# A decoder block's opening stage: the third conditioning slab requested ahead of the key weights, its sums spread over four banks, the second slab's products interleaved with the square sums

### Which function is being tuned?

```python
mod = jax.nn.silu(c) @ w_ada[l] + b_ada[l]
shift1, scale1, gate1, shift2, scale2, gate2 = [m[:, None, :] for m in jnp.split(mod, 6, axis=-1)]
h = rms_norm(x, norm1_gain[l]) * (1.0 + scale1) + shift1
proj = h @ w_in[l]
...
x = x + gate1 * mix
x = x + gate2 * peer(rms_norm(x, norm2_gain[l]) * (1.0 + scale2) + shift2, ...)
```

### What does the change do?

SyncE asks for slab 2 directly behind `x`, ahead of the eight pieces of key weights. Slabs 0 to 3 sum in banks 4, 5, 2 and 3 (`ada_bank`), so no slab waits for a copy out of its bank. The eight products of slab 1 stand one behind each of the eight square sums, and `columns(0)` stands behind them. ScalarE copies row 0 ahead of the squares and row 1 ahead of the two roundings of the key weights (`split_hi`), where all four copies stood behind these; rows 2 and 3 stay behind them.

```diff
--- before.py
+++ after.py
@@ -161,6 +161,7 @@
     mean, newton = m.at("mean", [P, SEQ], 128), m.at("newton", [P, SEQ], 130)
     ht = m.at("ht", [P, 2, SEQ], 124)
     bank = m.bank
+    ada_bank = [bank[b] for b in (4, 5, 2, 3)]
     s_small, s_x, s_wada = m.sem("c_small"), m.sem("c_x"), [m.sem(f"c_wada{i}") for i in range(4)]
     s_iota, s_ident = m.sem("c_iota"), m.sem("c_ident")
     s_xt, s_xtc = m.sem("c_xt"), m.sem("c_xtc")
@@ -194,9 +195,9 @@
             row(par_row[:, 24:32], a["dn_dt_bias"])
             sp.dma_start(wada[0][:], wada_v[:, :, 0:512]).then_inc(s_wada[0], 16)
             sp.dma_start(x_nat[:], a["x"].rearrange("o (t p) d -> p (o t) d", p=P)).then_inc(s_x, 16)
+            sp.dma_start(wada[2][:], wada_v[:, :, 1024:1536]).then_inc(s_wada[2], 16)
             for u in range(2):
                 st.load(sp, 0, u, True, key_pieces(w_in, u))
-            sp.dma_start(wada[2][:], wada_v[:, :, 1024:1536]).then_inc(s_wada[2], 16)
             for u in range(2):
                 st.load(sp, 1, u, False, [(slice(0, SLAB), w_in[:, :, SLAB * u:SLAB * u + SLAB])])
 
@@ -226,14 +227,17 @@
             pe.transpose(bank[2][:, 0:72], rowsA[:], m.ident[0:72, 0:72])
             pe.transpose(bank[2][:, 128:227], rowsB[:], m.ident[0:99, 0:99])
             pe.matmul(bank[3][:, 0:32], m.ones[0:1, :], par_row[:], start=True, stop=True).then_inc(s_rows, 1)
+            def ada_chunk(j, n):
+                k = ADA_CHUNKS[n]
+                ins = pe.matmul(ada_bank[j][0:1, :], m.silu_c[:, k:k + 1], wada[j][:, k, :],
+                                start=(n == 0), stop=(n == KC - 1))
+                if n == KC - 1:
+                    ins.then_inc(s_ada, 1)
+
             def ada(j):
                 pe.wait_ge(s_wada[j], 16)
-                if j >= 2:
-                    pe.wait_ge(s_row, j - 1)
-                for n, k in enumerate(ADA_CHUNKS):
-                    last = pe.matmul(bank[4 + j % 2][0:1, :], m.silu_c[:, k:k + 1], wada[j][:, k, :],
-                                     start=(n == 0), stop=(n == KC - 1))
-                last.then_inc(s_ada, 1)
+                for n in range(KC):
+                    ada_chunk(j, n)
 
             def columns(j):
 
@@ -251,12 +255,14 @@
                 for t in range(NT):
                     last = pe.transpose(bank[k % 2][:, P * t:P * t + P], x_nat[:, t, P * k:P * k + P], m.ident[:])
                 last.then_inc(s_xt, 1)
+            pe.wait_ge(s_wada[1], 16)
             for k in range(KC):
                 pe.wait_ge(s_sq, k + 1)
                 last = pe.matmul(bank[6][:], m.ones[:], sq[:, k % 2, :], start=(k == 0), stop=(k == KC - 1))
                 last.then_inc(s_ms, 1)
-
-            for j in range(1, ADA_SLABS):
+                ada_chunk(1, k)
+            columns(0)
+            for j in range(2, ADA_SLABS):
                 ada(j)
                 columns(j - 1)
             columns(ADA_SLABS - 1)
@@ -278,6 +284,10 @@
                 act.dma_start(wada[j][:], wada_v[:, :, 512 * j:512 * j + 512]).then_inc(s_wada[j], 16)
             act.wait_ge(s_cols, 1)
             nc.scalar.activation(m.silu_c[:], m.colA[:, 0:KC], ACT.Silu).then_inc(s_sc, 1)
+            def row(j):
+                act.wait_ge(s_ada, j + 1)
+                nc.scalar.activation(ada_row[:, j, :], ada_bank[j][0:1, :], ACT.Copy).then_inc(s_row, 1)
+            row(0)
             for k in range(KC):
                 act.wait_ge(s_xtc, k + 1)
                 if k >= 2:
@@ -286,11 +296,11 @@
             act.dma_start(m.xT_dram, xT[:].rearrange("p k n -> p (k n)")).then_inc(s_xst, 16)
             act.wait_ge(s_msr, 1)
             nc.scalar.activation(rs[:], rs[:], ACT.Sqrt).then_inc(s_sqrt, 1)
+            row(1)
             for u in range(2):
                 st.split_hi(act, u, u, 64, True)
-            for j in range(ADA_SLABS):
-                act.wait_ge(s_ada, j + 1)
-                nc.scalar.activation(ada_row[:, j, :], bank[4 + j % 2][0:1, :], ACT.Copy).then_inc(s_row, 1)
+            for j in range(2, ADA_SLABS):
+                row(j)
             act.wait_ge(s_modc, 1)
             for k in range(KC):
                 act.wait_ge(s_ht, k + 1)
```

### Where does the old version spend its time?

The page is one execution under the profiler, slowest core; times in us unless marked ns, Lnnn a source line. Parts: engine busy times, 40 slices in busy tenths (PEclk is TensorE's granted clock), DMA queues, the critical chain, the costliest instruction groups (busy, mean ns, idle before and its releaser), DMA issues.

```text
span 2314.9 us, 35852 instructions
## 1 busy us (share of the span) xinstructions
PE 2231.1 (96%) x14109; PEld 1952.0 (84%) x14109; DVE 1680.0 (73%) x3265; ACT 910.7 (39%) x1592; POOL 714.2 (31%) x646
## 2 busy tenths in 40 slices
PE   6899998999999999999999999999999999999998
PEld 2687787889887779889999999888888888888887
DVE  4387775554455855259998998788888888878887
ACT  2334665223123425345555555333333333333332
POOL 0255773000000000026774334433333333333330
PEclk9999998999999999999999999999999999999999
DMA  8233341111113232234445568999899899899893
GB/s 292 88 103 111 119 128 46 29 29 33 46 53 109 86 125 81 91 120 135 130 143 165 191 219 295 362 325 324 316 322 320 317 324 321 315 345 323 315 326 119
DMA packets 224998, 442.36 MB, mean 191 GB/s; under 512 B 22423, under 2 KB 138304, under 8 KB 224576
## 3 DMA queue, kind: packets, MB, share of 16 engines
q1 hardware_dynamic: 177040, 270.19, 35.0%
q0 software_dynamic: 45568, 163.60, 20.0%
q10 hardware_dynamic: 2224, 6.29, 0.7%
HBM read 394.16 MB, written 45.88 MB: 190 GB/s over the span
## 4 chain that ended last, share of the span: by engine, by line
PE 46%; DVE 8%; ACT 1%; DMA 1%; issue 0%; SPq 0%; POOL 0%; ACTq 0%; POOLq 0%
PE bank L2096 22%; DVE hot_j L2338 5%; PE bank L1994 5%; PE bank L2082 4%; PE bank L2080 4%; PE bank L2081 4%; PE bank L2000 2%; PE bank L1964 2%; DVE hot_i L2333 2%; PE bank L1974 2%; PE bank L2016 1%; DMA u_raw<-in_peer_u_dram 1%; PE bank L2064 1%; DMA ug<-in_peer_u_dram,gidx 0%; DVE o_nat L2419 0%
## 5 line engine op out<-in xcount | busy, mean ns | idle before, releaser
L1926 POOL TENSOR_TENSOR ua_lo<-ua,ua_hi 128x512 fp32r<-128x512 f32 x128 | 193.9, 1533 | 389.1 <-ACT ua L2131 388.8
L1919 POOL DMA_INDIRECT ug<-in_peer_u_dram,gidx x128 | 146.1, 1142 | 335.1 <-DVE ug L2348 332.1
L2096 PE MATMUL bank<-vt_hi,wg_hi 128*128 128x512 f32 x768 | 246.2, 402 | 0.7 <-DVE wg_lo L2381 0.7
L2096 PE MATMUL bank<-vt_lo,wg_hi 128*128 128x512 f32 x768 | 237.8, 391 | 0.0
L2096 PE MATMUL bank<-vt_hi,wg_lo 128*128 128x512 f32 x768 | 237.5, 390 | 0.0
L2367 DVE TENSOR_TENSOR vt_lo<-vt_raw,vt_hi 128x1024 fp32r<-128x1024 f32 x128 | 156.4, 1222 | 101.5 <-ACT vt_hi L2217 101.5
L1948 POOL DMA_INDIRECT vg<-in_peer_v_dram,gidx x128 | 130.0, 1015 | 226.9 <-DVE g_acc L2363 217.2
L1994 PE MATMUL bank<-h_hi,ua_hi 128*128 128x384 f32 x512 | 177.4, 346 | 1.9 <-ACT ha L2144 1.9
L2080 PE MATMUL bank<-h_hi,uT_hi 128*128 128x384 f32 x512 | 177.6, 347 | 0.0
L2217 ACT ACTIVATE vt_hi<-vt_raw 128x1024 fp32r<-128x1024 f32 x128 | 135.1, 1055 | 96.7 <-PE bank L2096 95.2
L2233 ACT ACTIVATE wg_hi<-wt 128x384 fp32r<-128x384 f32 x127 | 66.9, 526 | 269.3 <-DVE wt L2377 269.3
(11 more groups left out here) (452 smaller groups left out, 5518.2 us busy)
## 6 DMA issues: line engine op xcount, KB each, us to landing
u_raw<-in_peer_u_dram SPq DMA_DIRECT2D x128, 512.0 KB
vt_raw<-in_peer_v_dram SPq DMA_DIRECT2D x128, 512.0 KB
gates<-g_stage SPq DMA_DIRECT2D x12, 2048.0 KB, 8.6
gate<-gates SPq DMA_DIRECT2D x32, 768.0 KB
pj_raw<-in_w_in_dram SPq DMA_DIRECT2D x16, 1024.0 KB, 5.4
ada_w<-in_w_ada_dram POOLq DMA_DIRECT2D x32, 512.0 KB, 4.6
hid_keep<-ha POOLq DMA_DIRECT2D x64, 192.0 KB, 4.3
hl<-hid_keep SPq DMA_DIRECT2D x64, 192.0 KB
```

Source lines behind the costliest of these rows:

```text
L1919: nc.gpsimd.indirect_dma_start(ug[s % RING][:], None, u_rows, bass.IndirectOffsetOnAxis(m.gidx[:, s:s + 1].bitcast(U32), 0)).then_inc(s_ug ...
L1926: nc.gpsimd.tensor_tensor(ua_lo[b % 2][:, 4 * q:4 * q + 4, :], ua[b % 2][:, 4 * q:4 * q + 4, :], ua_hi[b % 2][:, 4 * q:4 * q + 4, :].bitca ...
L2096: ins = pe.matmul(y_bank[t][q][:], w[n % 2][:, tok], v[n % 2][:, 512 * q:512 * q + 512], start=(first and i == 0), stop=(last and i == 2))
```

### What were the times without the change?

| what | value |
|---|---|
| time, median of three executions | 2312.17 us (2311.32 to 2315.13) |
| the profiled execution: its own time, and its span in the profile | 2315.13 us, 2314.9 us |
| TensorE busy over the span | 2231.1 us (96%) |
| granted TensorE clock, mean over the span | 0.980 of full speed |
| the stretch from 0 to 90.7 us, up to the end of the first phase | TensorE busy 68.57 us, clock 0.92, DMA 186 GB/s |

### Faster or slower?

Change in run time: -0.28%.

The time fell from 2314.57 us to 2306.43 us (medians of 21 executions each; before 2309.09 to 2320.09, after 2302.83 to 2314.79). The ratio is 0.9972, with a 95% interval of 0.9964 to 0.9981: faster by 0.28%, or about 6.5 us of 2314.57 (the two medians themselves lie 8.1 us apart). The prediction said 2305.8 us.

What follows compares the result with a forecast made beforehand. TensorE's program order was taken to bound the first phase up to the modulation columns. Savings of 3.55, 2.27 and 0.57 us, summed as 6.4, were to reach the end undiminished, giving 2305.8 us, range 2303.0 to 2308.8.

Steps and rivals of the forecast that it cites:

- both terms: TensorE at slab 2: 3.55 us of idle time goes, and running at full clock gives back 2.27 us.
- the slab's request, moved ahead of the keys: Slab 2, requested directly behind x, should land well before slab 1 is done, removing TensorE's 3.55 us idle time.
- banks and copies permit the gain: The four banks and earlier copies permit the 6.4 us saving; the copies themselves gave no visible wait.
- 0.57 us of filled waits: Square sums on TensorE: 16 passes take 7.60 us against a slab's 7.03; slab 1's products fill the waits, saving 0.57.
- the projection to start cold as before: Behind the modulation columns: the projection should start cold after its short idle, with no change in time counted.
- a late `x` that shares its queue with the slab: If the queue interleaves x with slab 2, transposes and all that follow shift: some 3.7 us back, 2309.5 us.
- late keys: Strongest way to slower: keys land near 61 us, their split stands ahead of row 3's copy; about 2314 us.
- The later key split: Inverse root and key split end some 5.5 us later but still precede the columns at about 61.3: priced at nothing.
- the predicted 6.4 us: First phase up to the columns: 3.55, 2.27 and 0.57 us together, expected to reach the end undiminished.

### Why was the prediction right on the time, and where its steps failed?

The main cause of the gain: TensorE no longer waits for the third slab (slab 2 of the four 2 MB pieces of `w_ada`, counted from 0). Before, it idled 3.55 us for it and then ran it in 9.30 us at a granted clock of 0.75; after, it does not idle and runs it in 7.03 us at 1.00. That is 5.8 us, and both terms came out as predicted. Which edits bring it about, and what else went into the sum, came out otherwise in part.

**Which edit removes the idle time.** The prediction gave it to the slab's request, moved ahead of the keys, with the earlier copies to permit it. That pair does remove it: with both, and slab 1's products in one block behind the square sums, TensorE did not idle before the third slab. But the moved request alone left the time as it was (ratio 1.0003): the keys then came last and beside the 2 MB store of the transposed `x`, their rounding on ScalarE waited 5.77 us for them, the copy of row 0 stood behind it, and TensorE idled 4.45 us for that copy. And in the whole change the moved request is not needed, which the prediction did not see: with everything but that request the stretch from the first square sum to the columns was 33.78 us, the same as with all of it. The reason lies in the order of two transfers. Where slab 1's products stand between the square sums, ScalarE's squares and the store behind them come later (41.3 us, not 35.3), so a slab requested behind the keys has most of its way before the store begins: it landed in 9.9 us, at about 42.8, where it took 15.8 beside the store and landed at about 48.5. At 42.8 it is in place even for 45 us, when TensorE was free for it in the kernel before. No run moved the store alone. By the Trainium skill, "DMA: Bandwidth & Descriptors", section on queues, rings and completion order, each DMA engine takes turns between the queues that have work. The two landing times agree with that.

**What the gain needs.** With the banks and the earlier copies alone the kernel took 1.0011 of the time of before, and TensorE idled 4.26 us for the slab. With the copies in place, either the earlier request or the products between the sums was enough. The prediction's remark that banks and copies permit the gain was half right. The banks do not matter: with two banks and their waits put back the stretch was 33.79 us. The copies matter: they showed no wait before only because the keys came early enough, and with the moved request alone their place cost 4.45 us. Whether products between the sums would work with the copies left in their old place was not tried.

**Products between the sums.** The prediction counted 0.57 us of filled waits as gain. It was a loss: sums and slab 1 took 14.49 us before (29.46 to 43.95) and 15.94 after (29.76 to 45.70), 1.45 us more. The sums no longer waited for ScalarE's squares, which were done some 2 us ahead of them; what the prediction left out is a price for the change from one kind of product to the other. At 0.43 us for each of an fp32 product's two passes, a sum and a product would take 1.72 us; placed alternately they took 2.00, so each of the eight rounds cost 0.28 us. In pairs, with half as many changes, the same work took 14.79 us; in two blocks it took 14.49 again, and the stretch from the first sum to the columns fell from 33.78 to 32.34 us. This is the term of the sum that was mis-sized: +0.57 was −1.45. The sum at the columns was therefore 4.45 us from the first square sum on (38.23 less 33.78), and 4.15 on the clock of the trace, since the sums began 0.30 later; the prediction had 6.4.

**What came back behind the columns.** The prediction expected the projection to start cold as before. It did, at half clock, but for a shorter time: from the columns to the second phase it took 22.13 us, not 23.21. The windows of before show this (the granted clock stands ahead of the last two columns):

```profile
67.69:71.30 3.61, 0.00 (x0) 0.03 (x1) 3.08 (x8) 1.52 (x2) 0.00 (x0) 0.85 0.00 0
71.30:77.00 5.70, 5.70 (x14) 4.44 (x15) 5.47 (x10) 2.44 (x3) 0.00 (x0) 0.50 0.00 0
```

and those of after:

```profile
63.54:67.16 3.62, 0.00 (x1) 0.03 (x1) 3.09 (x8) 1.52 (x2) 0.00 (x0) 0.54 0.00 0
67.16:72.00 4.84, 4.84 (x14) 3.86 (x15) 4.65 (x9) 2.32 (x3) 0.00 (x0) 0.64 0.00 0
```

In both, TensorE stood idle for the same 3.65 us. Before, the clock was still full for most of it (0.85 on average) and then stayed at half over the first 13 products, some 0.43 us apart; after, it fell sooner (0.54) and was full again after 8 products, whose successors follow in 0.23. Five products at about 0.2 us make nearly all of the 1.08. With slab 1 in one block the clock went as before (13 slow products, 23.18 us), and 1.05 us of its 1.44 us gain was lost there. The Trainium skill, "TensorE: Matmul & The Clock Gate", Part 1, says that the number of slow products at a start varies from run to run of the same kernel. The traces here agree that it varies (8 and 13), though between kernels: they hold one execution of each. From the columns to the second phase the four kernels with products between the sums took 21.86 to 22.53 us and the four without 22.83 to 23.21; no run shows why, so whether this 1.08 us belongs to the change is open.

**The two ways it might have failed**, by the prediction a late `x` that shares its queue with the slab, and late keys, did not occur. `x` landed 17.2 us after its request as before, so the slab behind it in the queue did not hold it up. The keys did travel slowly, at 211 to 288 GB/s against 410 for the slabs, but were there when ScalarE first wanted them, at 46.59 us. The later key split was priced at nothing, and rightly: it ended at 57.5 us, 7.8 later than before, and VectorE still idled 6.06 us for the columns.

**The sum at the end.** 5.23 us were gained before the second phase, 0.23% of the time, and the interval of the measured gain is 0.19% to 0.36%. So the first phase accounts for the result within its uncertainty, and the predicted 6.4 us was close because a loss of 2 us against plan was half made up by the clock, which is luck. So is part of the nearness of 2305.8 us: it was counted down from 2312.17, the median of three executions, where the median of 21 was 2314.57. The two profiled executions differ by another 3.4 us behind that point, in code that is the same. Over the eight profiled kernels this remainder lies between 2217.0 us (moved request alone) and 2224.0 (before) with no relation to what was edited, so it is not put down to the change.

### What carries over to other kernels?

A transfer moved forward pushes another one back: before the gain is counted, follow what now arrives last to the engine that waits for it, and see what stands behind that wait in program order. A wait that shows zero in a profile may be zero only because something else is early. And filling gaps of TensorE by alternating two kinds of product is worth it only if the gaps are larger than the cost of each change; larger groups pay it less often.

### What did the runs show of the hardware that was not expected?

Changing from a product with 128-column weights into one bank to one with 1-column weights into another, and back, cost TensorE about 0.28 us at full clock, beside 0.86 us for the two passes of each such fp32 product. A 2 MB load landed in 9.9 us when a 2 MB store began 8.4 us after its request, and in 15.8 to 16.2 us when it began 2.3 to 2.5 us after.
